# Weights of pieces 4 to 175 loaded two pieces at a time: 86 transfers of 2 MB with rows of 16 KB

**Profile.** How to read it: one execution, slowest core, us unless ns; L and a number is a source line. 1 busy time by engine, 2 the same in 40 slices (tenths; PEclk the granted TensorE clock), 3 DMA queues, 4 the chain that set the end, 5 groups by cost and what they waited for, 6 DMA issues and landing times.

```text
span 599.2 us, 6529 instructions; the slowest of 8 cores (593.7 to 599.2 us)
## 1 busy us (share of the span) xinstructions
PE 464.2 (77%) x1906; PEld 328.6 (55%) x1906; DVE 486.4 (81%) x469; ACT 399.7 (67%) x318; POOL 10.4 (2%) x27
## 2 busy tenths in 40 slices
PE   4999798888973978879769787697876977667593
PEld 4777476565542656556546555465554545444372
DVE  2736869999779998898898988889788777687795
ACT  4636648778786868667667666666665667665682
POOL 2000010100000000000000000000000000000000
PEclk9999679999895989789798898988989998989987
DMA  8999998999999999999999999999999999999980
GB/s 249 329 341 339 331 313 287 337 337 345 345 342 329 344 335 343 343 344 328 343 337 340 344 346 336 342 333 345 339 345 344 338 326 348 342 346 343 318 247 26
DMA packets 29812, 194.60 MB, mean 325 GB/s; under 512 B 3543, under 2 KB 3591, under 8 KB 7074
## 3 DMA queue, kind: packets, MB, share of 16 engines
q1 hardware_dynamic: 29474, 193.98, 95.9%
q0 software_dynamic: 304, 0.21, 0.1%
HBM read 193.59 MB, written 0.58 MB: 324 GB/s over the span
## 4 chain that ended last, share of the span: by engine, by line
DMA 41%; PE 20%; DVE 17%; issue 11%; ACT 9%; DVEq 1%; ACTq 0%; SPq 0%
DMA raw<-w_up 23%; DMA raw<-w_down 14%; DVE w_lo L781 13%; PE acc L327 8%; ACT w_hi L558 7%; PE acc L328 7%; DMA raw<-w_out 3%; DMA raw<-w_in 2%; PE acc L360 1%; PE acc L358 1%; PE acc L359 1%; DVE gate_y L1036 1%; DVE f_sum L941 1%; DVE gate_y L1034 0%; PE tp L383 0%
## 5 line engine op out<-in xcount | busy, mean ns | idle before, releaser
L781 DVE TENSOR_TENSOR w_lo<-raw,w_hi 128x2048 fp32r<-128x2048 f32 x177 | 400.2, 2287 | 73.1 <-ACT w_hi L558 53.0
L558 ACT ACTIVATE w_hi<-raw 128x2048 fp32r<-128x2048 f32 x177 | 334.2, 1909 | 98.5 <-DMA raw<-w_up 46.0
L327 PE MATMUL acc<-w_hi,mix 128*112 128x512 f32 x416 | 183.3, 441 | 56.7 <-DVE w_lo L781 55.8
L328 PE MATMUL acc<-w_lo,mix 128*112 128x512 f32 x416 | 177.0, 425 | 0.0
L327 PEld LDWEIGHTS acc<-w_hi,mix 128*112 128x112 f32 x416 | 80.2, 193 | 103.5 <-issue 80.3
L327 PE MATMUL acc<-w_hi,h_st 128*112 128x512 f32 x176 | 75.0, 426 | 35.3 <-DVE w_lo L781 35.0
L328 PEld LDWEIGHTS acc<-w_lo,mix 128*112 128x112 f32 x416 | 80.6, 194 | 22.9
L328 PE MATMUL acc<-w_lo,h_st 128*112 128x512 f32 x176 | 72.4, 411 | 0.0
L327 PE MATMUL acc<-w_hi,a 128*122 128x512 f32 (+1 forms) x144 | 60.1, 422 | 15.4 <-DVE w_lo L781 15.2
L327 PEld LDWEIGHTS acc<-w_hi,h_st 128*112 128x112 f32 x176 | 32.6, 185 | 58.1 <-issue 48.8
L328 PE MATMUL acc<-w_lo,a 128*122 128x512 f32 (+1 forms) x144 | 58.0, 407 | 0.0
(11 more groups left out here) (129 smaller groups left out, 253.4 us busy)
## 6 DMA issues: line engine op xcount, KB each, us to landing
raw<-w_up SPq DMA_DIRECT2D x88, 1024.0 KB, 19.2
raw<-w_down SPq DMA_DIRECT2D x39, 1024.0 KB, 20.5
raw<-w_in SPq DMA_DIRECT2D x34, 1024.0 KB, 13.0
raw<-w_out SPq DMA_DIRECT2D x16, 1024.0 KB, 15.2
raw<-w_down SPq DMA_DIRECT2D x20, 256.0 KB, 10.4
xxt<-xx_t SPq DMA_DIRECT2D x1, 640.0 KB, 8.6
vecs_sb<-vecs SPq DMA_DIRECT2D x1, 547.0 KB, 6.4
xt<-x_t SPq DMA_DIRECT2D x1, 464.0 KB, 3.8
```

Of the source, the lines that this page charges most:

```text
L327: pe.matmul(bank, lhs, hi, start=first, stop=False)
L328: return pe.matmul(bank, lhs, lo, start=False, stop=last)
L558: act.activation(w_hi[:, p % HI, :], raw[:, p % RAW, :], ACT.Copy).then_inc(hi_done, 1)
L781: dve.tensor_tensor(w_lo[:, p % LO, :], raw[:, p % RAW, :], w_hi[:, p % HI, :].bitcast(F32), ALU.subtract).then_inc(lo_done, 1)
```

**Timings so far.**

- time, median of 3 runs: 602.36 us (601.59 to 602.37)
- profiled execution, its own time: 600.73 us
- its span on the slowest core: 599.2 us (593.7 to 599.2 over the cores)
- VectorE / TensorE / ScalarE busy in the span: 486.4 / 464.2 / 399.7 us
- moved, mean rate over the span: 194.60 MB, 325 GB/s
- rate in the fastest of 40 equal slices: 348 GB/s
- packets, those under 8 KB: 29812, 7074
- chain that ended last, by engine: DMA 41%, PE 20%, DVE 17%, issue 11%, ACT 9%

**Computes.**

```python
def block(x, ...):
    p = rmsnorm(x, g_mix_pre) @ w_in
    ya, new_pool = pool_mixer(p[..., :o1], ...)        # windowed means, a linear map per group
    yb, new_conv = short_conv_mixer(...)               # b * conv3(c * h)
    yc, v_rows = sgu_mixer(...)                        # u * (tril(W) v + b) in chunks of 128
    x = x + rmsnorm(jnp.concatenate([ya, yb, yc], axis=-1) @ w_out, g_mix_post)
    gate, val = jnp.split(rmsnorm(x, g_ffn_pre) @ up, 2, axis=-1)
    f = (gelu(conv3(gate) + cb) * val) @ down
    return x + rmsnorm(f, g_ffn_post), ...
```

**Patch.** The host lays two neighbouring pieces side by side, so that each partition's row holds 16 KB of two pieces. Pieces 4 to 175 are loaded as 86 pairs, each into two neighbouring slots of the ring; a pair's transfer waits until both slots are free, and both pieces count as landed when the whole pair has landed. Pieces 0 to 3, piece 176 and the five last ones are loaded alone, from half rows of the paired blocks.

```diff
+SINGLE = 4
+PAIRS = FINE // 2 * 2
...
-    w_up = given("w_up", [P_DOWN - P_UP, P, PIECE])
+    w_up = given("w_up", [(P_DOWN - P_UP) // 2, P, 2 * PIECE])
...
-                return src[p - first]
+                o = p % 2 * PIECE
+                return src[(p - first) // 2, :, o:o + PIECE]
+
+    def pair(p):
+        for src, first in ((w_down, P_DOWN), (w_up, P_UP), (w_out, P_OUT), (w_in, 0)):
+            if p >= first:
+                return src[(p - first) // 2, :, :]
...
+            def load_pair(p):
+
+                if p >= RAW:
+                    sp.wait_ge(lo_done, p - RAW + 2)
+                sp.dma_start(raw[:, p % RAW:p % RAW + 2, :].rearrange("p s c -> p (s c)"),
+                             pair(p)).then_inc(pair_landed[p % RAW // 2], 16)
...
-            for p in range(3, 9):
-                load(p)
+            load(3)
+            for p in range(SINGLE, 8, 2):
+                load_pair(p)
...
-            for p in range(9, 20):
-                load(p)
+            for p in range(8, 20, 2):
+                load_pair(p)
...
-            for p in range(20, FINE):
+            for p in range(20, PAIRS, 2):
+                load_pair(p)
+            for p in range(PAIRS, FINE):
                 load(p)
...
-                    act.wait_ge(landed[p % RAW], 16 * (p // RAW + 1))
+                    if SINGLE <= p < PAIRS:
+                        act.wait_ge(pair_landed[p % RAW // 2], 16 * ((p - SINGLE) // RAW + 1))
+                    else:
+                        act.wait_ge(landed[p % RAW], 16 * (1 + (p >= PAIRS and p % RAW < SINGLE)))
...
+    def paired(w):
+        return np.ascontiguousarray(w.reshape(-1, 2, P, PIECE).transpose(0, 2, 1, 3).reshape(-1, P, 2 * PIECE))
```

More of the change, by code:

```diff
@@ L106, in result @@
         return nc.dram_tensor(name, shape, F32, kind="ExternalOutput").ap()
-    w_in = given("w_in", [P_OUT, P, PIECE])
-    w_out = given("w_out", [P_UP - P_OUT, P, PIECE])
-    w_up = given("w_up", [P_DOWN - P_UP, P, PIECE])
-    w_down = given("w_down", [PIECES - P_DOWN, P, PIECE])
+    w_in = given("w_in", [P_OUT // 2, P, 2 * PIECE])
+    w_out = given("w_out", [(P_UP - P_OUT) // 2, P, 2 * PIECE])
+    w_up = given("w_up", [(P_DOWN - P_UP) // 2, P, 2 * PIECE])
+    w_down = given("w_down", [(PIECES - P_DOWN) // 2, P, 2 * PIECE])
     x_t = given("x_t", [P, KD * NM])
@@ L219, in build @@
         landed = [sem(f"landed{i}") for i in range(RAW)]
+        pair_landed = [sem(f"pair_landed{i}") for i in range(RAW // 2)]
         tile_landed = [sem(f"tile_landed{i}") for i in range((PIECES - FINE) * KQ)]
@@ L1237 @@
     wdown_p = pieces(ffn_down[0], KQ, C).reshape(-1, P, PIECE)
-    shared = {"w_in": np.ascontiguousarray(win_p), "w_out": np.ascontiguousarray(wout_p),
-              "w_up": np.ascontiguousarray(wup_p), "w_down": np.ascontiguousarray(wdown_p),
+    def paired(w):
+        return np.ascontiguousarray(w.reshape(-1, 2, P, PIECE).transpose(0, 2, 1, 3).reshape(-1, P, 2 * PIECE))
+    shared = {"w_in": paired(win_p), "w_out": paired(wout_p), "w_up": paired(wup_p), "w_down": paired(wdown_p),
               "g_mix_post": np.ascontiguousarray(g_mix_post), "g_ffn_post": np.ascontiguousarray(g_ffn_post),
```

**Forecast.** The prediction took the DMA transfers to bound the kernel where the change acts. It added 1 us for the gap at 90 to 96 us and 0.7 us for the last pieces to 602.4, giving 604 us, range 593 to 609.

**After the run.** The kernel now needs 0.57% more time.

| | before | after |
|---|---|---|
| time, median of 10 runs | 601.85 us (600.14 to 603.04) | 605.03 us (602.22 to 607.77) |
| profiled execution, its own time | 600.73 us | 605.76 us |
| spans of the eight cores, mean | 597.1 us | 601.1 us |

The ratio of the times is 1.0057, with a 95% interval of 1.0039 to 1.0075: the changed kernel is slower by 3.4 us (0.57% of 601.85), with an interval of 2.3 to 4.5 us.

A forecast was written before the change was run, and what follows sets the result against it.

The forecast's parts named there:

- the transfers set the pace: In the stage of `up`: DMA engines always busy at 339 GB/s, a 1.05 MB piece about 3.1 us, VectorE 2.3, ScalarE 1.9.
- SyncE's issues are off the path: Halving the number of transfers gains nothing by itself, as SyncE spends 474 us waiting for slots.
- the granularity of the pairs: At 90 to 96 us, where the queue already loses 1.7 us: gap grows by at most half a pair, likeliest about 1 us.
- a wait of 12.0 us: At 90 to 96 us: the existing gap was said to lie behind a wait for a slot of up to 12.0 us.
- in the stages with a full queue nothing would show: Steady stages: later landing and later release of pairs were to cost nothing there.
- lead that is lost: Pairs usable after the second landing, slots back after the second subtraction: 3 to 6 us off a lead of 19 us.
- the rate of the long rows: Streaming: 0 gain counted; the other side was 339 to 345 GB/s, 10 us over some 560 us, time 594 us.
- The argument against: Near the end, rows of 2 KB still moved 368 GB/s at share 0.99, so row length seemed not to hold 339 GB/s.
- the last pieces: At the end, where tiles follow a piece's release closely: may lose another 0.5 to 1 us.
- The sum: Whole kernel: 602.4 + 1 for the gap + 0.7 for the last pieces, or 604 us; chance of slower 0.43.

**Why the change costs 3.4 us, and where the prediction held.**

The kernel with the pairs took 605.03 us for 601.85 us. The cause is that the ring of 8 slots is filled and emptied by twos: a pair's transfer waits until both of its slots are free, and both pieces are usable only when the whole 2 MB has landed. Where VectorE does other work between pieces, the queue of transfers then runs empty: the DMA engines stand idle for 9.0 us in the stretches from 54 to 108 us and from 180 to 225 us (mean of the eight cores), for 2.7 us before. With release and landing by two, but single transfers of 1 MB and rows of 8 KB, the kernel was slower by 0.70% (0.37 to 1.03), so the loss needs no long rows. With pairs up to piece 71 alone it was slower by 0.89% (0.62 to 1.17); with pairs from piece 72 on, away from both stretches, the ratio was 0.9978 (0.9948 to 1.0008). With the release alone by two it was slower by 0.41% (0.13 to 0.69); with the landing alone by 0.24% (-0.07 to 0.55), which noise could make.

The two halves act in two ways. The release in twos starts the idle time: alone it gave 2.4 us from 54 to 108 us, for 0.8 us with single pieces in the same session. The landing in twos delays VectorE directly: alone it put piece 51 back by 3.3 us on cores 4 to 7, whose DMA engines idled no longer than with single pieces. A ring of 7 slots without pairs shows the same from the other side: the DMA engines idle 5.2 us from 54 to 108 us, about as long as the 5.5 us of the change, but VectorE is only 3.3 us behind the kernel before at piece 51, for 7.2 us with the change.

Point by point:

- The prediction said that the transfers set the pace and that SyncE's issues are off the path. This held: the DMA share is 1.00 from 265 to 540 us in both kernels, and half as many issues bought nothing that can be told from noise.
- It put the cost at the granularity of the pairs, where the queue already ran dry at 90 to 96 us, and gave it 1 us. The mechanism was right and the term too small: from 54 to 108 us the idle time rose from 2.1 to 5.5 us, by 3.4 us. The step that erred was to price only the gap that was open already (shares of 0.53 and 0.92 in two steps of 3 us). At 60 to 75 us, where the share was still about 1.0, the queue was near its end: there the changed kernel falls to 0.89 on its slowest core and to 0.77 on another, behind a wait for two slots of 12.5 us where 7.8 us was the longest before. The prediction also put a wait of 12.0 us ahead of that gap; the waits read by stretch show it at the start of the kernel, where it ends at 20.6 us.
- It said that in the stages with a full queue nothing would show. This missed the second gap. At about 200 us the DMA engines were never idle before, though SyncE already waited 9.6 us for one slot while VectorE worked on the norm between the two halves of the layer. With pairs the wait is for the second subtraction after the norm, 13.4 us, and the engines are idle for 3.5 us from 180 to 225 us, for 0.6 us before. A share of 1.00 did not tell how little was left in the queue. The wait is not enough by itself: with only the release by two it was 12.7 us, and the idle time there stayed at 0.6 us. With only the landing by two, or with 7 slots, it was 0.5 us; with both halves by two and transfers of 1 MB, 1.1 us. What this gap costs is not shown: VectorE was already 7.2 us late at piece 51, before it, and is 7.4 us late at piece 84, after it. The late landing, too, was counted only as lead that is lost, at nothing where the queue is full; alone it put piece 51 back by 3.3 us.
- It counted 0 for the rate of the long rows. The profile after shows a little more: from 265 to 540 us the mean over the eight cores is 344, 343 and 344 GB/s in three stages, for 339, 340 and 341 before, and 340, 341 and 339 in the kernel with pairs up to piece 71 only. A second comparison is less clear: in a session in which the kernel before took 610.53 us, the kernel with pairs from piece 72 on moved 336 and 339 GB/s from 265 to 365 and from 365 to 465 us (mean of cores 0 to 3), and three kernels with transfers of 1 MB 334 to 337 on the same cores. The argument against, 368 GB/s with rows of 2 KB in 3 us near the end, was a short stretch set against a difference of 1%. By the Trainium skill, "DMA: Bandwidth & Descriptors", section "Why small descriptors are slow (HBM only)", each packet has a fixed cost of about 3 cycles beside 32 bytes a cycle; as an estimate from that page, a row of 8 KB takes 256 + 3 cycles, so two rows in one packet would save 3 of 518 cycles, about 0.6%. The first comparison agrees in sign, with 1%; the second gives 0.5% by the means, within its spread.
- One percent of the 275 us from 265 to 540 us is 2.8 us, and the change lost 2.9 us less than its added idle time. The two sizes fit, but that the long rows pay the time back is not shown: the kernel with pairs from piece 72 on gained 0.22% with an interval that holds zero, and in the kernel with pairs up to 71 VectorE's lag also shrank, from 6.5 us at piece 48 to 2.8 us at piece 176, without long rows.
- It gave the last pieces, whose tiles follow the release of a piece closely, 0.5 to 1 us. Nothing of it shows: VectorE finishes piece 176 4.6 us later than before, and the spans end 4.0 us later.
- The sum was 1.7 us for a measured 3.4 us. By idle time the two gaps are 3.4 and 2.9 us in place of 1 and 0, and the end 0 in place of 0.7; 2.9 us of that did not reach the time, and why is not settled. That 604 came so near to 605.03 us is in part luck, as terms that were too small and time that was got back offset each other.

From 265 to 540 us the cores run at 338 to 343 GB/s before and at 340 to 345 GB/s after, at a share of 1.00 (one reading of 0.99) in both. By the Trainium skill, "HBM Reference", section "Specifications (TRN2)", two cores share a domain's bandwidth, with about 358 GB/s for each. The traces lie near it, every core 4 to 6% below; that the memory is the limit isn't shown by a run here.

Open: why the second gap is 3.5 us with pairs and 1.1 us with both halves by two and transfers of 1 MB. The latter ran where the steady rate was lower, 336 GB/s for 344, which may have drained the queue more slowly; the size of the transfers wasn't tried against it in the same surroundings. Open too: what of the 3.4 us is due to idle DMA engines and what to late landings.

**What to carry to other kernels.**

Before making transfers larger in a ring of fixed size, look for the longest stretch in which no slot comes free, and work out what is in the queue then: a DMA share of 1.00 does not say how much is left. Grouping two slots acts on both ends: slots come free later, and data is usable later, which the DMA share does not show. The loss appears where the consumer pauses, here in the first 225 of 600 us; pairs from piece 72 on cost nothing measurable. When rows are already 8 KB and all cores stream, the most that longer rows offered here was 1% of the rate.

**What the runs showed of the hardware.**

- With all eight cores loading, rows of 16 KB in place of 8 KB went with 343 to 344 GB/s per core in place of 339 to 341 in one pair of traces; in another session it was 336 and 339 for 334 to 337.
- The idle time of the DMA engines at 60 to 105 us, together with the landing in twos, reached VectorE's subtractions only later: a lag of 1.0 us at piece 24, done at about 108 us, 3.5 us at piece 36 and 7.5 us at piece 48.
- With landing by two alone, VectorE fell 3.3 us behind at piece 51 on cores whose DMA engines idled no longer than with single pieces.
